# Turning q, k and the normalised attention output by DMA in a hybrid decoder layer

### What does this kernel compute?

```python
h = rmsnorm(x, g_pre_mix)
u_pool, q, k, v, g_ret, g_a, g_r = split(h @ w_in)
a = pool_mix(concat(pool_buf, u_pool), w_pool) * pool_scale
q = rotary(q, pos); k = rotary(k, pos) * DK ** -0.5      # 8 heads, DK 128, DV 256
o, R = retention(q, k, v, ret_state)   # chunks of 128: (q k^T * decay) v + (q R) * xi; R = R * g + (k zeta)^T v
o = (o - mean(o)) * rsqrt(var(o) + EPS) * gn_gain        # per head
m = sigmoid(g_a) * a + sigmoid(g_r) * silu(g_ret) * o
x1 = x + rmsnorm(m @ w_out, g_post_mix)
up = rmsnorm(x1, g_pre_ffn) @ w_up                       # then a causal conv of 3 taps, gelu(gate) * val
y = x1 + rmsnorm(f @ w_down, g_post_ffn)
```

### What was edited?

The turns of q and k (40, of 128 x 512 bf16) and of the normalised output (36; the context chunk's four stay on TensorE) become transposing DMAs from SP's queue. ScalarE's copies out of PSUM go with them. SP's head-pair loop now follows `HP_STEPS`; in it the first five state loads come after the first q/k turn, and the next pair's mask is loaded at the sixth chunk iteration. The last `sc` and `ot` steps move to one or two gates earlier, `mT` gets a wider pitch with an offset, `vS` another address, and waits on the new semaphores guard the buffers.

```diff
-    tail = {2: [("tr", 9)], 3: [("sc", 9)], 4: [("ot", 8), ("o", 9), ("z", 9)], 6: [("ot", 9)]}
+    tail = {2: [("tr", 9)], 3: [("sc", 9), ("ot", 8)], 4: [("o", 9), ("z", 9), ("ot", 9)]}
...
+def turn_of(n):
+    return 2 if n == 0 else n % 2
...
-        mT = V("mT", 36928, BF16, "p (k n) -> p k n", k=16)
+        mT = V("mT", 37376, BF16, "p (k n) -> p k n", k=16)[:, :, 14:1168]
...
 # tensor_program
-                    elif step == "tr":
-                        w.wait_ge(v_rot, (hp, n))
-                        claim(6, 7)
-                        pv = PH(6).bitcast(BF16).rearrange("p (h n) -> p h n", h=4)
-                        for h in range(4):
-                            ins = e.transpose(out=pv[:, h, :], in_=qk[n % 2][:, h, :], identity=identb)
...
                     elif step == "sc":
-                        w.wait_ge(a_T, ("tr", hp, n))
+                        w.wait_ge(d_qT[n % 2], (hp, n))
...
-                    elif step == "ot":
+                    elif step == "ot" and ti == CTX:
...
 # scalar_program, normalise
+                if n == 3:
+                    w.wait_ge(p_att, ("ot", hp, 1))
+                elif n > 3:
+                    w.wait_ge(d_oT[n % 2], (hp, n - 2))
+                elif hp > 0:
+                    w.wait_ge(d_oT[turn_of(n)], (hp - 1, (0, 9, 8)[n]))
...
 # scalar_program, step "vb"
+                        if hp > 0:
+                            w.wait_ge(v_m, ("m", hp - 1, 3))
...
 # scalar_program, step "tr"
-                        w.wait_ge(p_att, ("tr", hp, n))
-                        e.copy(out=qkT[n % 2], in_=PH(6).bitcast(BF16).rearrange("p (h n) -> p h n", h=4)).then_inc(
-                            a_T.h, a_T.up(("tr", hp, n)))
...
 # vector_program, step "qk"
                         if n >= 2:
                             w.wait_ge(a_kpp, (hp, n - 2))
+                            w.wait_ge(d_qT[n % 2], (hp, n - 2))
...
 # vector_program, step "m1"
-                        w.wait_ge(a_T, ("ot", hp, 9))
+                        w.wait_ge(a_T, ("ot", hp, 1))
+                        for t in (0, 8, 9):
+                            w.wait_ge(d_oT[turn_of(t)], (hp, t))
...
 # sync_program
             for hp in range(4):
+                for step, n in HP_STEPS:
+                    if step == "va" and n == 0:
+                        for s in range(5):
+                            load_state(hp, s)
+                    elif step == "u" and n == 5 and hp < 3:
+                        if hp > 0:
+                            w.wait_ge(v_st, ("S", hp - 1, 9))
+                        e.dma_start(out=mask[(hp + 1) % 2], ...
+                    if step == "qk":
+                        w.wait_ge(v_rot, (hp, n))
+                        if n == 2:
+                            w.wait_ge(v_st, ("qTm", hp))
+                            w.wait_ge(v_st, ("S", hp, 0))
+                        elif n > 2:
+                            w.wait_ge(p_att, ("o", hp, n - 2))
+                        elif hp > 0:
+                            w.wait_ge(p_att, ("o", hp - 1, 8 + n))
+                        e.dma_start_transpose(out=qkT[n % 2], in_=qk[n % 2].rearrange("p h d -> p (h d)")).then_inc(
+                            d_qT[n % 2].h, d_qT[n % 2].up((hp, n), 16))
+                    elif step == "ot" and LOOP[n] != CTX:
+                        w.wait_ge(a_gn, (hp, n))
+                        c0, c1 = cols_of(LOOP[n])
+                        e.dma_start_transpose(out=mT[:, 4 * hp:4 * hp + 4, c0:c1],
+                                              in_=onS if n == 0 else on[n % 2]).then_inc(
+                            d_oT[turn_of(n)].h, d_oT[turn_of(n)].up((hp, n), 16))
...
+                    elif step == "seq":
+                        s = n
+                        w.wait_ge(v_st, ("Rs", hp, s))
+                        e.dma_start(out=nr_s[seq_no(s), 2 * hp:2 * hp + 2].rearrange("h d v -> d h v"), in_=Rs[s % 5]).then_inc(
+                            d_sto[s % 5].h, d_sto[s % 5].up((hp, s), 16))
+                        if s >= 1 and s + 4 < 16:
+                            load_state(hp, s + 4)
```

More of the change, by code:

```diff
@@ L161, in seq_no @@
     return 4 * (k % 4) + k // 4
-def ot_bank(n):
-    return 4 if n == 0 else 3 if n >= 8 else 2
+def turn_of(n):
+    return 2 if n == 0 else n % 2
 def down_slot(i):
@@ L225, in place @@
             return o
-        B_HT, B_MT, B_MISC, B_W, B_F, TOTAL = 0, 40960, 77888, 143936, 209472, 212800
+        B_HT, B_MT, B_MISC, B_W, B_F, TOTAL = 0, 40960, 78336, 143936, 209472, 212800
         place(B_HT, B_MT, ("hT", 40960))
-        place(B_MT, B_MISC, ("mT", 36928))
+        place(B_MT, B_MISC, ("mT", 37376))
         place(B_F, TOTAL, ("tab", 2080), ("identb", 256), ("stat", 512), ("gns", 256))
@@ L237, in build_program @@
         place(A["htok"], B_W, ("mask0", 2048), ("mask1", 2048), ("u", 5120), ("zT", 4640), ("Rf", 2048), ("Rbf", 1024),
[1 row of a table removed]
[1 row of a table added]
               ("STm0", 512), ("STm1", 512), ("kpp0", 512), ("kpp1", 512), ("kS", 512), ("on0", 1024), ("on1", 1024),
               ("uo", 1024), ("bands", 2560), ("wpool", 2048), ("qTm", 2048), ("st", 10240), ("Rb", 8192),
-              ("kppm", 1024), ("spare", 544))
+              ("kppm", 1024), ("vS", 1024), ("spare", 544))
         place(A["st"], B_W, ("sret", 4 * NF), ("sr", 4 * NF), ("sa", 4 * NF))
@@ L296, in build_program @@
         d_wo = [S("d_wo%d" % i) for i in range(16)]
-        d_h2 = [S("d_h2%d" % i) for i in range(10)]
+        d_h2 = [S("d_h2%d" % i) for i in range(2)]
+        d_qT = [S("d_qT%d" % i) for i in range(2)]
+        d_oT = [S("d_oT%d" % i) for i in range(3)]
         d_gf = S("d_gf")
@@ L311, in build_program @@
                   d_np, d_sc0, d_sc, d_nc, d_misc, d_gb, d_yc] + d_x + d_ht + d_wk[0] + d_wk[1] + d_qk + d_v + d_g + d_mask + d_st + d_sto
-                 + d_wo + d_h2 + [d_gf] + d_bx + d_x1 + d_ut + d_up + d_dn + d_fg + d_fx + d_dx + d_y)
+                 + d_wo + d_h2 + d_qT + d_oT + [d_gf] + d_bx + d_x1 + d_ut + d_up + d_dn + d_fg + d_fx + d_dx + d_y)
         hT = V("hT", 40960, BF16, "p (k n) -> p k n", k=16)
         hT0 = V("hT0", 28672, BF16, "p (k n) -> p k n", k=16)
-        mT = V("mT", 36928, BF16, "p (k n) -> p k n", k=16)
-        Mw = [V("mT", 8192, BF16, "p (k n) -> p k n", boff=9232 * i, k=16) for i in range(4)]
-        Mall = V("mT", 36928, BF16, "p (q n) -> p q n", q=4)
+        mT = V("mT", 37376, BF16, "p (k n) -> p k n", k=16)[:, :, 14:1168]
+        Mw = [V("mT", 8192, BF16, "p (k n) -> p k n", boff=9344 * i, k=16) for i in range(4)]
+        Mall = V("mT", 37376, BF16, "p (q n) -> p q n", q=4)
         h2T = V("hT", 37376, BF16, "p (k n) -> p k n", k=16)[:, :, 14:1168]
@@ L517, in tensor_program @@
                         rbf_key = ("R0", hp)
-                    elif step == "tr":
-                        w.wait_ge(v_rot, (hp, n))
-                        claim(6, 7)
-                        pv = PH(6).bitcast(BF16).rearrange("p (h n) -> p h n", h=4)
-                        for h in range(4):
-                            ins = e.transpose(out=pv[:, h, :], in_=qk[n % 2][:, h, :], identity=identb)
-                        ins.then_inc(p_att.h, p_att.up(("tr", hp, n)))
-                        release((6, 7), (a_T, ("tr", hp, n)))
                     elif step == "sc":
-                        w.wait_ge(a_T, ("tr", hp, n))
+                        w.wait_ge(d_qT[n % 2], (hp, n))
                         claim(6, 7)
@@ L576, in tensor_program @@
                         release((6, 7), (a_z, (hp, n)))
-                    elif step == "ot":
+                    elif step == "ot" and ti == CTX:
                         w.wait_ge(a_gn, (hp, n))
[L579 to L582, removed]
+                        claim(4, 5)
+                        src = on[1]
+                        pv = PH(4).bitcast(BF16)
                         for c in range(4):
@@ L586, in tensor_program @@
                         ins.then_inc(p_att.h, p_att.up(("ot", hp, n)))
-                        release((2 * ob, 2 * ob + 1), (a_T, ("ot", hp, n)))
+                        release((4, 5), (a_T, ("ot", hp, n)))
                     elif step == "sv":
@@ L696, in tensor_program @@
                 for t in range(3 * c + 1, 3 * c + 4):
-                    w.wait_ge(d_h2[t], "all")
+                    w.wait_ge(d_h2[t % 2], t)
                 claim(2 * bank, 2 * bank + 1)
@@ L838, in scalar_program @@
                                ).then_inc(a_z.h, a_z.up((hp, n)))
-                    elif step == "ot":
+                    elif step == "ot" and ti == CTX:
                         w.wait_ge(p_att, ("ot", hp, n))
-                        c0, c1 = cols_of(ti)
-                        pv = PH(2 * ot_bank(n)).bitcast(BF16).rearrange("p (c n) -> p c n", c=4)
-                        e.copy(out=mT[:, 4 * hp:4 * hp + 4, c0:c1], in_=pv[:, :, 128 - (c1 - c0):128]).then_inc(
```

(38 more changed lines are left out.)

### Where does the old version spend its time?

One profiled execution on the slowest core, in us unless ns is written; L12 is line 12 of the kernel. 1 busy time (PEld: TensorE's weight loads), 2 busy tenths in 40 slices (PEclk: granted clock), 3 DMA queues, 4 the chain that ended last, 5 costly groups with the idle time before them and its releaser, 6 DMA issues.

```text
span 2185.1 us, 33746 instructions; the slowest of 8 cores (2177.4 to 2185.1 us)
## 1 busy us (share of the span) xinstructions
PE 2113.9 (97%) x12672; PEld 1187.7 (54%) x12672; DVE 921.6 (42%) x1689; ACT 816.5 (37%) x1679; POOL 106.1 (5%) x204
## 2 busy tenths in 40 slices
PE   5699999999999999999999999999999999999998
PEld 3356565556555665554445666666666665444443
DVE  4554533553255335432655554545454543000023
ACT  2563431452144215511435555555555553000010
POOL 1000010001000100010000000000000001001000
PEclk9899999999999999999999999999999999999999
DMA  9757482639253835485866343435343436937289
GB/s 156 178 138 154 91 141 36 140 83 151 40 133 76 139 61 130 74 136 117 214 190 135 58 78 59 78 59 78 59 78 58 76 60 124 168 73 135 54 226 299
DMA packets 101532, 247.56 MB, mean 113 GB/s; under 512 B 26342, under 2 KB 64354, under 8 KB 87402
## 3 DMA queue, kind: packets, MB, share of 16 engines
q0 software_dynamic: 28800, 133.95, 39.5%
q1 hardware_dynamic: 69980, 102.01, 16.5%
q10 hardware_dynamic: 2592, 9.44, 1.2%
HBM read 328.68 MB, written 46.35 MB: 172 GB/s over the span
## 4 chain that ended last, share of the span: by engine, by line
PE 83%; DMA 8%; ACT 4%; DVE 3%; issue 2%; DVEq 0%; POOL 0%; SPq 0%; ACTq 0%; POOLq 0%
PE ps L700 31%; PE ps L626 17%; PE ps L716 13%; PE ps L494 6%; PE ps L679 4%; PE ps L503 3%; PE ps L485 3%; DMA arena<-xall 2%; DMA arena<-xs 2%; PE ps L468 1%; DMA arena<-x1d 1%; DMA y_main<-arena 1%; ACT arena L799 1%; DVE arena L1051 1%; DMA arena<-arena 1%
## 5 line engine op out<-in xcount | busy, mean ns | idle before, releaser
L700 PE MATMUL ps<-arena 128*128 128x384 bf16 (+1 forms) x4224 | 687.9, 326 | 1.4 <-DMA arena<-arena 1.4
L700 PEld LDWEIGHTS ps<-arena 128*128 128x128 bf16 x4224 | 413.2, 98 | 276.0 <-issue 1.7
L626 PE MATMUL ps<-arena 128*128 128x384 bf16 (+1 forms) x2304 | 380.2, 326 | 0.1
L716 PE MATMUL ps<-arena 128*128 128x512 bf16 x1584 | 342.2, 379 | 0.4 <-DVE arena L1268 0.4
L626 PEld LDWEIGHTS ps<-arena 128*128 128x128 bf16 x2304 | 224.4, 98 | 147.4 <-issue 0.4
L716 PEld LDWEIGHTS ps<-arena 128*128 128x128 bf16 x1584 | 154.9, 98 | 187.4 <-issue 0.8
L1223 DVE SCALAR_TENSOR_TENSOR arena<-arena 128x1184 f32<-128x1184 f32 x88 | 127.7, 1452 | 266.3 <-ACT arena L936 257.5
L863 ACT ACTIVATE arena<-ps 128x386 f32<-128x386 f32 x144 | 70.0, 492 | 273.2 <-PE ps L626 235.1
L494 PE MATMUL ps<-arena 128*128 128x512 bf16 x640 | 149.2, 379 | 0.0
L485 PE MATMUL ps<-arena 128*128 128x512 bf16 x640 | 144.7, 379 | 0.0
L951 ACT ACTIVATE arena<-ps 128x512 bf16<-128x512 f32 x36 | 21.5, 597 | 299.5 <-PE ps L716 289.8
(11 more groups left out here) (151 smaller groups left out, 1966.5 us busy)
## 6 DMA issues: line engine op xcount, KB each, us to landing
arena<-wup POOLq DMA_DIRECT2D x44, 1024.0 KB, 10.2
arena<-wg POOLq DMA_DIRECT2D x48, 512.0 KB, 12.8
arena<-wdn POOLq DMA_DIRECT2D x44, 512.0 KB, 9.7
arena<-xall SPq DMA_DIRECT2D x17, 1024.0 KB, 7.8
arena<-sr SPq DMA_DIRECT2D x64, 256.0 KB, 4.4
nr_s<-arena SPq DMA_DIRECT2D x64, 256.0 KB, 3.3
x1d<-arena SPq DMA_DIRECT2D x9, 1024.0 KB, 3.9
arena<-x1d SPq DMA_DIRECT2D x9, 1024.0 KB, 13.9
```

Of the source, the lines that this page charges most:

```text
L626: ins = e.matmul(ps[:, bank * 512:bank * 512 + c1 - c0], lhsT=G[i % 6][:, kc, :], rhs=hT[:, kc, 126 + c0:126 + c1], start=(kc == 0), stop= ...
L700: ins = e.matmul(ps[:, bank * 512:bank * 512 + c1 - c0], lhsT=wb[:, kc, hf * 128:(hf + 1) * 128], rhs=h2T[:, kc, c0:c1], start=(kc == 0), ...
L716: ins = e.matmul(PSf(bank), lhsT=actT[:, kc, 128 * t:128 * t + 128], rhs=DS[down_slot(pc)][:, kc % 4, :], start=(kc == 0), stop=(kc == NJ ...
```

### How fast was the old version?

| | |
|---|---|
| time, median of 3 runs | 2186.55 us (2186.53 to 2187.07) |
| profiled execution: time, span of slowest core | 2186.63 us, 2185.1 us |
| TensorE matmul busy | 2113.9 us, 97% |
| VectorE, ScalarE busy | 921.6 us (42%), 816.5 us (37%) |
| the chain that ended last | PE 83%, DMA 8%, ACT 4%, DVE 3% |
| SP's transposing DMAs | 9, all after the head pairs |

### What happened to the run time?

New time over old: 1.0032, so close to no change.

The changed kernel takes 2193.18 us (median of 6 runs, 2189.9 to 2198.62) against 2186.54 us before in the same series: ratio 1.0032, 95% interval 1.0019 to 1.0045. It was forecast 1.8% faster (2148 us) and is 0.3% slower. The profiled execution took 2192.37 us, with a span of 2190.8 us on its slowest core. Some executions of these kernels run in a slower state, at a lower granted clock on the cores of a die; the medians and ratios of this document leave those out.

The account below looks back on a forecast made before the run. The prediction took TensorE to bound the kernel: 15.4 + 13.9 us of transposes and 11.1 + 0.9 us of waits, 41.3 us, off 2186.55 gave 2145 us; with a few us of new waits, 2148 us, range 2140 to 2165.

Parts of the forecast that it names:

- TensorE bounds the head pairs, and work taken from its stream comes off the end: Four head pairs: TensorE, busy 97% of the span with few waits, sets the time; removed work comes off nearly one for one.
- A turn that lands within 5 us fits: Between rotated q and k and their scores, TensorE has other work, two projections alone 7.3 us, covering a 5 us landing.
- delays only VectorE beside the gates: End of the chunk steps: the last output turn would hold up only VectorE, beside the gates; no size given.
- A few us of new waits: Allowance for waits the change would add, a few us in all, on top of the 2145 us.
- the sum: Head pairs: 15.4 + 13.9 + 11.1 + 0.9 = 41.3 us off 2186.55, giving 2145 us.
- The sizes of the removed terms: TensorE's stream: 160 q/k transposes 15.4 us, 144 of 160 output transposes 13.9 us, waits for ScalarE's copies 11.1 and 0.9 us.
- the 41.3 us that the prediction took off: Head pairs: total of TensorE's removed transposes, 15.4 and 13.9 us, and removed waits, 11.1 and 0.9 us.
- The strongest way to slower: SP's in-order queue: turns behind state traffic or weights reach scores late, 40 times 2.15 us, giving 2231 us; slower's chance 0.11.
- The later state loads: Head pair's start: the first state loads, issued later, would still come two chunks ahead of their use.

### Why was the prediction wrong?

The main cause: the small turning DMAs were issued behind large prefetches of weights and landed late. Once per head pair a turn of q and k came just behind 3 MB of gate weights and landed after up to 19.3 us instead of 2.4; TensorE stood still for it, 20.9 us in all on the profiled core, and in three of the four head pairs then ran on at half its clock. At the end of the chunk steps, where the next pair's weights are issued, output turns landed after up to 15.7 us, VectorE waited for them, and TensorE's gates waited 7.3 us for VectorE. With the first of these bursts of weights held until turns had landed, the same kernel took 0.9965 of the time of the kernel before, instead of 1.0032; with both held, 0.9896; and with the first one then issued in pairs, so that the sample states came in time, 0.9862 (2153.7 us). That last kernel is called the well-timed one below. The same holds in the kernel before were worth nothing (1.0003).

- **TensorE bounds the head pairs, and work taken from its stream comes off the end.** Right: with the late landings gone, in the well-timed kernel, TensorE's 22.0 us less of work and 11.2 us less of idle time in the head pairs (821.0 us on one core, against 854.2 before) brought the kernel down by 1.38%, 30 us of 2186.5.

- **"A turn that lands within 5 us fits."** The step that failed: that the turns would land within 5 us was taken over from other DMAs, and the first of each head pair took 16.3 to 19.3. The condition was fair: the first turn was issued at 166.6 us and its scores were ready to run at 179.9 us (186.0 less the wait of 6.13), 13 us later. Whether it lands in time was read from nine transposing DMAs of the output projection, 4.4 to 6.7 us. In that stretch GpSimd's weight queue moves nothing; the queues of the kernel before from 1053 to 1160 us show SP's alone beside a few packets of instructions:

```profile
q1 hardware_dynamic: 20904, 20.46, 68.8%
q8 instruction: 4, 0.07, 0.3%
q14 instruction: 2, 0.02, 0.1%
```

  A head pair's start has six weights of 512 KB in flight instead. There the two queues moved 688 and 516 packets in the same 16 us, so a turn of 250-byte packets seems to wait for a packet of some 3.6 KB again and again. With the weights held behind them, the first turns landed after 2.4 to 2.8 us. I looked at what a turn takes, not at what is in flight where it's issued.

- **The last output turn "delays only VectorE beside the gates".** This failed too. VectorE waited 39.8 us for output turns, and TensorE's gates for VectorE, 7.3 us on the profiled core and 13.8 on another:

```profile
DVE arena L1158 <- DMA arena<-arena: 39.8, 4, 17.1
```

  Only the two last `ot` steps were moved, by one and two gates; the last `sc` stayed where it was.

- **"A few us of new waits."** Mis-sized. On the profiled core TensorE's new waits are 20.9 us for q/k turns, 7.3 us in the gates behind a late output turn, 2.5 and 2.0 us for VectorE and 2.0 us more for output weights (4.3 instead of 2.3), 34.7 us. The idle of the head pairs grew by 20.5 us only because 14 us of old waits went.

- **The clock was not in the sum.** Behind the waits for late turns, the longest of 6.1 and 7.3 us, the granted clock was 0.50 in four stretches, 30.6 us together. TensorE was busy 826.5 us in the head pairs, and 815.6 us with the same work at the full clock on a core of the well-timed kernel: 10.9 us. In the four stretches it was busy 20.4 us, of which half, 10.2 us, is the lower clock's cost by estimate. The Trainium skill tells of this kind of loss in "TensorE: Matmul & The Clock Gate", section "HAM oscillation — how this bites in real kernels": waits for DMA throttle the engine, and the next burst starts cold. The 16 matmuls of the u projection behind the first wait, 3.62 us instead of 1.91, agree.

- **The sizes of the removed terms.** The prediction took 15.4 + 13.9 = 29.3 us of transposes from their groups' busy time, as the section on the profile before reads it. Where the clock stayed up, TensorE's busy time in the head pairs fell by 22.0 us for 304 instructions, 72 ns each, not 96. The busy time of a group of short matmuls includes time in which the neighbours' matmuls ran as well, so a part of it stays when the group goes. Here two matmuls of 0.27 us start 0.11 us apart:

```profile
199.83 0.27 PE L535 MATMUL ps<-arena 128*128 128x256 bf16 x1
199.94 0.27 PE L537 MATMUL ps<-arena 128*128 128x256 bf16 x1
```

  TensorE's waits for ScalarE's copies, 11.1 + 0.9 us, did go whole.

- **The account.** On the two profiled cores the head pairs grew by 863.5 - 854.2 = 9.3 us: -22.0 of transposes, +10.9 of clock, +20.5 of idle time add up to +9.4. Of the 41.3 us that the prediction took off (transposes and waits), the well-timed kernel delivers 30.

- **The strongest way to slower.** The prediction, which gave slower a chance of 0.11, priced turns that reach the scores late behind state traffic or weights, at 2.15 us for each of 40. The weights were the right suspect, the state loads weren't: issuing the first five later changed nothing (1.0034). And of the turns of q and k it wasn't each but one per head pair, up to 6.1 us each on the profiled core, with the clock behind it.

- **The later state loads.** Right that they come in time: ScalarE, which reads the states first, waited 1.2 us for them in the changed kernel, 0.4 before.

How the late output turns split between engines busy with weights and the standstill below stays open; holding the second burst as well as the first removed both.

### What carries over to other kernels?

A small DMA on the way between two engines is as late as the packets it has to alternate with, so read its landing from a stretch with the same queues in flight, not from the same instruction elsewhere, and hold large prefetches with slack until it has landed, but no longer: the weights held one by one made the state loads late instead. Take what a short matmul group is worth from the busy time of the whole stretch, not from its own row. And count a wait on TensorE with the matmuls behind it at the lower clock.

### What did the runs show of the hardware that was not expected?

On the profiled core of the changed kernel, the last output turn of the second head pair, issued at 504 us, took 15.7 us although little was moved meanwhile. The DMA view from 502 to 522 us in 40 slices, GB/s, with two weights of 1 MB, two of 512 KB and the turn issued in it:

```profile
GB/s 82 147 164 164 262 164 213 213 203 119 167 91 25 57 9 33 9 42 17 9 18 34 43 0 17 34 17 17 33 60 75 9 181 157 246 219 205 283 297 186
...
arena<-wv POOLq DMA_DIRECT2D x2, 1024.0 KB, 21.7
...
arena<-arena SPq DMA_TRANSPOSE x1, 15.7
```

From about 508 to 518 us the engines moved 0 to 75 GB/s with work outstanding on both queues. Single packets of the weights, of 4 KB, took 4.8 to 9.7 us there. Packets over 4 us were in the traces of the changed kernel and of the two runs that left the second burst of weights in place (the first burst alone held, the state loads issued later), on some of their cores, all but a few at the end of a head pair's chunk steps; the kernel before, with and without its weights held, and the two runs with both bursts held had none. Since the time is that of the slowest core of eight, a standstill on one core is enough: the cores' spans were 2177.4 to 2185.1 us before and 2170.0 to 2190.8 us after. What stops the engines there wasn't found.
